# A two-layer decoder trunk with expert tables: the first table's rows are requested one group ahead of the second's

### What does this kernel compute?

```python
def peer_ffn(xn, w_query, subkeys, u_tbl, v_tbl):      # 2 chunks of 128 tokens, 8 heads, top 16
    ...
        q = (xc @ w_query).reshape(C, PEER_HEADS, 2, PEER_KEY_DIM)
        s = jnp.einsum('chpd,hpnd->chpn', q, subkeys).astype(jnp.float32)
        s1, i1 = lax.top_k(s[:, :, 0], PEER_TOPK)
        s2, i2 = lax.top_k(s[:, :, 1], PEER_TOPK)
        ...
        top_s, top_c = lax.top_k(cand, PEER_TOPK)
        idx = (...)                                     # one of 16384 experts, 16 per token and head
        gate = jax.nn.softmax(top_s, axis=-1)
        act = jax.nn.gelu(jnp.einsum('chkd,cd->chk', u_tbl[idx], xc).astype(jnp.float32), approximate=False)
        coef = (gate * act).astype(xc.dtype)
        return jnp.einsum('chk,chkd->cd', coef, v_tbl[idx])
```

### What does the change do?

GpSimd now issues u(0), v(0), u(1), then in turn one v row of group 1 and one u row of group 2, then u(K) before v(K-1) for every later group, in turn again for u(63) and v(62), and v(63) last. The other engines follow: TensorE combines group K-1 in slot K from group 2 on; ScalarE makes the diagonals of K-1 around the gelu of K; VectorE makes a group's coefficients after the search for the next experts and after the slot's mixer work, and adds a finished chunk's sums after the search instead of before it. The second table's indices get a third buffer.

```diff
@@ -437,7 +437,7 @@
         picked = sb("picked", [P, 2, TOPK])
         expert_f = sb("expert_f", [P, TOPK])
         expert = [sb(f"expert{b}", [P, TOPK], U32) for b in range(2)]
-        expert_v = [sb(f"expert_v{b}", [P, TOPK], U32) for b in range(2)]
+        expert_v = [sb(f"expert_v{b}", [P, TOPK], U32) for b in range(3)]
         top = [sb(f"top{b}", [P, TOPK]) for b in range(2)]
         negmax = sb("negmax", [P, 2])
         gate = [sb(f"gate{b}", [P, TOPK]) for b in range(2)]
@@ -476,6 +476,10 @@
         v_row = [rows[:, U_SLOTS + j, :] for j in range(V_SLOTS)]
         flat = rows[:, :, :].rearrange("p s d -> p (s d)")
         first_gain = v_row[6]
+
+        FIRST_LATE = GROUPS
+        LAST_GROUP = GROUPS * STEPS - 1
+
         w_place = [wring[:, j] for j in range(W_RING)] + [
             flat[:, j * KT * COLS:(j + 1) * KT * COLS].rearrange("p (k n) -> p k n", n=COLS) for j in range(W_EARLY)]
         assert W_EARLY * KT * COLS == (U_SLOTS + V_SLOTS) * D
@@ -681,45 +685,67 @@
                 k = g * GROUP + j
                 nc.gpsimd.indirect_dma_start(
                     v_row[j], None, v_table,
-                    bass.IndirectOffsetOnAxis(ap=expert_v[n % 2][:, k:k + 1], axis=0)).then_inc(v_landed[j], 16)
-
-            def first_group():
-
-                early_weights_used(0)
-                pool.wait_ge(expert_ready, 1)
-                for j in range(GROUP):
-                    if j % 2 == 0 and j:
-                        early_weights_used(j)
-                    gather_u(0, 0, j)
-                for j in (6, 7, 0, 1, 2, 3, 4, 5):
-                    if j == 6:
-                        pool.wait_ge(first_near, 1)
-                        pool.sem_inc(slot_clear, 1)
-                        pool.wait_ge(expert_v_ready, 1)
-                    if j % 2 == 0:
-                        early_weights_used(U_SLOTS + j)
-                    gather_v(0, 0, j)
-
-            def gather_group(n, g):
-
-                K = GROUPS * n + g
+                    bass.IndirectOffsetOnAxis(ap=expert_v[n % 3][:, k:k + 1], axis=0)).then_inc(v_landed[j], 16)
+
+            def experts_of(K):
+
                 if K == 1:
                     pool.wait_ge(expert_ready, 2)
-                elif g == 0:
-                    pool.wait_ge(expert_ready, n + 2)
+                elif K % GROUPS == 0:
+                    pool.wait_ge(expert_ready, K // GROUPS + (2 if K else 1))
+
+            def second_experts_of(K):
+
+                if K % GROUPS == 0:
+                    pool.wait_ge(expert_v_ready, K // GROUPS + 1)
+
+            def first_row(K, j):
+
+                n, g = divmod(K, GROUPS)
+                if K:
+                    pool.wait_ge(dot_done, GROUP * (K - 1) + j + 1)
+                elif j % 2 == 0:
+                    early_weights_used(j)
+                gather_u(n, g, j)
+
+            def second_row(K, j):
+
+                n, g = divmod(K, GROUPS)
+                if j % 2 == 0:
+                    if K:
+                        pool.wait_ge(v_used, TWOS * (K - 1) + j // 2 + 1)
+                    else:
+                        early_weights_used(U_SLOTS + j)
+                        if j == V_SLOTS - 2:
+                            pool.wait_ge(first_near, 1)
+                            pool.sem_inc(slot_clear, 1)
+                gather_v(n, g, j)
+
+            def first_rows(K):
+                experts_of(K)
                 for j in range(GROUP):
-                    pool.wait_ge(dot_done, GROUP * (K - 1) + j + 1)
-                    gather_u(n, g, j)
-                if g == 0:
-                    pool.wait_ge(expert_v_ready, n + 1)
-                for j in range(GROUP):
-                    if j % 2 == 0:
-                        pool.wait_ge(v_used, TWOS * (K - 1) + j // 2 + 1)
-                    gather_v(n, g, j)
-
-            first_group()
-            for K in range(1, GROUPS * STEPS):
-                gather_group(K // GROUPS, K % GROUPS)
+                    first_row(K, j)
+
+            def second_rows(K):
+                second_experts_of(K)
+                for j in range(GROUP) if K else (6, 7, 0, 1, 2, 3, 4, 5):
+                    second_row(K, j)
+
+            first_rows(0)
+            second_rows(0)
+            first_rows(1)
+            experts_of(FIRST_LATE)
+            for j in range(GROUP):
+                second_row(FIRST_LATE - 1, j)
+                first_row(FIRST_LATE, j)
+            for K in range(FIRST_LATE + 1, LAST_GROUP):
+                first_rows(K)
+                second_rows(K - 1)
+            second_experts_of(LAST_GROUP - 1)
+            for j in range(GROUP):
+                first_row(LAST_GROUP, j)
+                second_row(LAST_GROUP - 1, j)
+            second_rows(LAST_GROUP)
 
 
         @block.tensor
@@ -971,10 +997,11 @@
                             last.then_inc(v_used, 1)
                     last.then_inc(v_used, 1)
 
-            def combine_pair(i):
-                for b in range(2):
-                    for g in range(GROUPS):
-                        combine(2 * i + b, b, g)
+            def combine_in_slot(K):
+
+                if K != FIRST_LATE:
+                    n, g = divmod(K if K < FIRST_LATE else K - 1, GROUPS)
+                    combine(n, n % 2, g)
 
             def transpose_subkeys(layer, quarters=range(2 * HEADS // 4)):
                 raw = weights_of("subkeys", layer).rearrange("p k n -> p (k n)")
@@ -1204,7 +1231,7 @@
 
 
             for t in range(SLOTS):
-                combine(t // GROUPS, (t // GROUPS) % 2, t % GROUPS)
+                combine_in_slot(t)
                 score_first = t in SCORED and TURNED.get(t) != SCORED[t]
                 if score_first:
                     score_asked(*SCORED[t])
@@ -1233,23 +1260,20 @@
 
             for c in range(CH):
                 for t in range(SLOTS):
-                    n = HEADS * (1 + c) + t // GROUPS
-                    combine(n, n % 2, t % GROUPS)
+                    combine_in_slot(SLOTS * (1 + c) + t)
                     mixer_slot(c, t)
-            first = (STEPS - HEADS) // 2
-            combine(2 * first, 0, 0)
+            first = SLOTS * (1 + CH)
+            combine_in_slot(first)
             query_pair(1, 2)
-            combine(2 * first, 0, 1)
+            combine_in_slot(first + 1)
             turn_pair(1, 2)
             score_pair(1, 2)
             query_pair(1, 3)
-            combine(2 * first + 1, 1, 0)
+            combine_in_slot(first + 2)
             turn_pair(1, 3)
             score_pair(1, 3)
-            combine(2 * first + 1, 1, 1)
-            for i in range(first + 1, STEPS // 2 - 1):
-                combine_pair(i)
-            combine_pair(STEPS // 2 - 1)
+            for K in range(first + 3, GROUPS * STEPS + 1):
+                combine_in_slot(K)
             assert taken[0] == len(fills) and halved[0] == len(halves)
 
 
@@ -1334,10 +1358,23 @@
             def weigh(n, b, g):
 
                 ks = slice(g * GROUP, (g + 1) * GROUP)
+                K = GROUPS * n + g
+                early = GROUP if K == LAST_GROUP else GROUP // 2
+                if K > FIRST_LATE:
+                    diagonals(K - 1, range(early))
                 act.wait_ge(dot_done, TOPK * n + ks.stop)
                 nc.scalar.activation(gelu[b][:, ks], dots[b][:, ks], ACT.Gelu).then_inc(gelu_done, 1)
-                act.wait_ge(coef_ready, GROUPS * n + g + 1)
-                for j in range(GROUP):
+                if K > FIRST_LATE and early < GROUP:
+                    diagonals(K - 1, range(early, GROUP))
+                if K < FIRST_LATE:
+                    diagonals(K, range(GROUP))
+
+            def diagonals(K, js):
+
+                n, g = divmod(K, GROUPS)
+                b = n % 2
+                act.wait_ge(coef_ready, K + 1)
+                for j in js:
                     k = g * GROUP + j
                     if (n, k) in ((STEPS - 1, TOPK - 2), (STEPS - 1, TOPK - 1)):
                         act.wait_ge(v_used, HEAD_TWOS * (n - 1) + HEAD_TWOS)
@@ -1620,6 +1657,7 @@
             for i in range(first + 1, STEPS // 2 - 1):
                 weigh_pair(i)
             weigh_pair(STEPS // 2 - 1, last=True)
+            diagonals(GROUPS * STEPS - 1, range(GROUP))
             nc.scalar.preload_act_table_set("natural_log_exp_and_others")
             for half in range(2):
                 cols = slice(half * D // 2, (half + 1) * D // 2)
@@ -1716,10 +1754,10 @@
                     for j in range(2):
                         yield slice(i * HP, (i + 1) * HP), slice(k0 + j, k1, 2), slice(j * HP, (j + 1) * HP), slice(k0 + i, k1, 2)
 
-            def experts_by_halves(b, layer):
+            def experts_by_halves(n, layer):
 
                 for to, rows, tokens, ks in halves_of(0, TOPK):
-                    last = nc.vector.tensor_scalar(expert_v[b][to, rows], expert_f[tokens, ks], float(layer * EXPERTS), None, ALU.add)
```

(19 more changed lines are left out.)

### What does the profiler show before the change?

One profiled execution on the slowest core, in us unless ns is written; L12 is line 12 of the kernel. 1 busy time (PEld: TensorE's weight loads), 2 busy tenths in 40 slices (PEclk: granted clock), 3 DMA queues, 4 the chain that ended last, 5 costly groups with the idle time before them and its releaser, 6 DMA issues.

```text
span 1553.1 us, 13591 instructions
## 1 busy us (share of the span) xinstructions
PE 1026.5 (66%) x4216; PEld 469.3 (30%) x4216; DVE 1035.8 (67%) x2716; ACT 397.5 (26%) x920; POOL 974.6 (63%) x1041
## 2 busy tenths in 40 slices
PE   9998867664745767736675678787757774444444
PEld 8984422221212332212221334333212221111111
DVE  3367667775777474837676747377778677767674
ACT  1122132222222323223321232333222332112122
POOL 0067757766776664756666664467757767777772
PEclk9999988788978887878887798988979787766667
DMA  9699999999999999999999999999999999999996
GB/s 329 201 339 391 406 406 409 408 406 403 409 409 407 398 404 403 380 406 406 406 406 405 391 401 402 397 377 409 406 406 409 409 410 409 410 409 409 409 409 240
DMA packets 194636, 607.57 MB, mean 391 GB/s; under 512 B 17596, under 2 KB 44292, under 8 KB 194564
## 3 DMA queue, kind: packets, MB, share of 16 engines
q0 software_dynamic: 147456, 536.94, 87.3%
q1 hardware_dynamic: 46976, 69.73, 12.7%
q10 hardware_dynamic: 132, 0.04, 0.0%
HBM read 605.59 MB, written 1.05 MB: 391 GB/s over the span
## 4 chain that ended last, share of the span: by engine, by line
DMA 32%; POOL 20%; PE 19%; DVE 13%; issue 9%; ACT 6%; DVEq 0%; POOLq 0%; ACTq 0%
DMA rows<-in_peer_v,expert_v 16%; DMA rows<-in_peer_u,expert 15%; POOL rows L682 12%; POOL rows L675 8%; DVE rows L1820 7%; PE sums L967 7%; PE banks L783 4%; PE banks L799 4%; DVE coef L1837 1%; ACT soft_diag L1346 1%; PE sums L792 1%; DMA wring<-in_attn_w_q 1%; ACT L1364 0%; PE banks L775 0%; PE banks L792 0%
## 5 line engine op out<-in xcount | busy, mean ns | idle before, releaser
L967 PE MATMUL sums<-rows,soft_diag 128*64 128x512 f32 x2048 | 576.9, 717 | 454.5 <-ACT soft_diag L1346 454.0
L1820 DVE SCALAR_TENSOR_TENSOR rows<-rows,xn_near 128x1024 f32<-128x1024 f32 x512 | 612.6, 1219 | 252.7 <-DMA rows<-in_peer_u,expert 240.8
L682 POOL DMA_INDIRECT rows<-in_peer_v,expert_v x512 | 491.1, 959 | 293.1 <-PE sums L967 155.0
L675 POOL DMA_INDIRECT rows<-in_peer_u,expert x512 | 480.9, 939 | 260.8 <-issue 125.3
L967 PEld LDWEIGHTS sums<-rows,soft_diag 128*64 128x64 f32 x2048 | 161.1, 163 | 845.6 <-ACT soft_diag L1346 545.4
L1346 ACT ACTIVATE soft_diag<-stacked,coef 128x64 f32<-128x64 f32 x512 | 160.7, 343 | 368.9 <-DMA rows<-in_peer_v,expert_v 296.2
L1338 ACT ACTIVATE gelu<-dots 128x8 f32<-128x8 f32 x64 | 13.3, 208 | 447.6 <-DVE rows L1820 445.7
L799 PE MATMUL banks<-wring,xT 128*128 128x512 f32 x160 | 75.7, 626 | 3.7 <-DMA wring<-in_attn_w_q 3.7
L1837 DVE SCALAR_TENSOR_TENSOR coef<-gelu,gate_inv,gate 64x4 f32<-64x4 f32 x256 | 56.6, 221 | 21.6 <-ACT gelu L1338 17.8
L1885 DVE SCALAR_TENSOR_TENSOR soft_diag<-banks,soft_diag 128x512 f32<-128x512 f32 (+1 forms) x8 | 7.7, 958 | 94.4 <-ACT soft_diag L1367 94.4
L783 PE MATMUL banks<-xT,rows 128*128 128x128 f32 x448 | 51.1, 276 | 1.7 <-DVE keyT L1939 0.9
(11 more groups left out here) (230 smaller groups left out, 956.2 us busy)
## 6 DMA issues: line engine op xcount, KB each, us to landing
wring<-in_w_kv SPq DMA_DIRECT2D x14, 1024.0 KB, 16.7
rows<-in_peer_u,expert POOLq DMA_INDIRECT x512, 15.2
rows<-in_peer_v,expert_v POOLq DMA_INDIRECT x512, 14.4
wkept<-in_peer_w_query SPq DMA_DIRECT2D x8, 1024.0 KB, 13.7
rows<-in_conv_w_in SPq DMA_DIRECT2D x7, 1024.0 KB, 12.0
wring<-in_peer_w_query SPq DMA_DIRECT2D x7, 1024.0 KB, 12.0
wring<-in_attn_w_q SPq DMA_DIRECT2D x7, 1024.0 KB, 16.5
wkept<-in_conv_w_out SPq DMA_DIRECT2D x4, 1024.0 KB, 12.2
```

What stands on the lines that cost most here:

```text
L675: nc.gpsimd.indirect_dma_start(u_row[j], None, u_table, bass.IndirectOffsetOnAxis(ap=expert[n % 2][:, k:k + 1], axis=0)).then_inc(u_landed ...
L682: nc.gpsimd.indirect_dma_start(v_row[j], None, v_table, bass.IndirectOffsetOnAxis(ap=expert_v[n % 2][:, k:k + 1], axis=0)).then_inc(v_land ...
L967: last = nc.tensor.matmul(sums[side * HP:(side + 1) * HP, half, :], diag[:, g * GROUP + j, :], v_row[j][:, half * 512:(half + 1) * 512], s ...
L1820: nc.vector.scalar_tensor_tensor(out=u_row[j], in0=u_row[j], scalar=1.0, in1=xn_near[:, :, :].rearrange("p a d -> p (a d)"), op0=ALU.mult, ...
```

### How long did it take before?

| | before |
|---|---|
| time, median of 3 runs | 1553.87 us (1553.73 to 1554.3) |
| the profiled execution: time, span | 1554.82 us, 1553.1 us |
| busy: TensorE, VectorE, GpSimd, ScalarE | 66%, 67%, 63%, 26% |
| mean DMA rate over the span | 391 GB/s |
| moved in all; by the row transfers | 607.57 MB; 536.94 MB |
| from issue to landing, median: u row, v row | 15.2 us, 14.4 us |
| GpSimd, one indirect DMA issued every | 1.24 us (0.94 us and a gap of 0.30 us) |

### What was expected?

The prediction took transfers, not an engine, to bound the kernel nearly everywhere: 1553.9 us, less 5 us won in the attention slots, plus 1 us given back at the start, made about 1550 us; range 1544 to 1557 us.

### Did it help?

Slower: a run takes 0.6% more time than it did.

The changed kernel takes 1563.04 us (median of 8 runs, 1562.39 to 1564.54), the kernel before 1553.93 us in the same runs: a ratio of 1.006 (1.0049 to 1.0071), 9.1 us slower. The profiled execution took 1565.05 us, with a span of 1563.3 us against 1553.1 us.

The account below looks back on a forecast made before the run.

Parts of the forecast that it names:

- the attention's dips: Stretches at 600 to 680 and 1000 to 1040 us lack 7 us of transfers together; 5 us counted as won.
- 1 us for the start: At the start, v rows of group 1 wait for experts: 6.5 us of late issue, mostly hidden, charged 1 us.
- A filled queue hides most: At the start, transfers already queued cover most of the 6.5 us of late issue; 1 us charged.
- one that nearly empties the queue: GpSimd's 11.6 us wait for TensorE's sums nearly empties a queue whose transfers land about 15 us after issue.
- the late issue: Group 1's v rows, formerly issued from 115.36 us, need experts written at 121.90 us: 6.5 us late, 1 us charged.
- the late addition: At each chunk change sums are added some 13 us later and may hold VectorE once; together under 1 us.
- I count 5 of the 7 us as won: In the attention slots, taking coefficients out of the chain behind GpSimd's v-buffer waits wins 5 of 7 us missing.
- The forecast's own rival: Start delay reaches transfers in full and attention's dips stay: about 1559 us; chance given for any slower result 0.17.
- the start's delay in full: Rival's first piece: the 6.5 us of late issue at the start reaches the transfers in full.
- dips that stay because of TensorE's mixer work: Rival's second piece: the attention's dips stay because TensorE's own mixer work makes them.
- the search, put at about 11 us: Between a group's last u row and next v row, 16 transfers (about 20 us) cover the search of about 11 us.
- a chunk's sums, put some 13 us later: At each chunk change the sums are added some 13 us later; cost together under 1 us.

### Why was the prediction wrong?

The forecast was 1550 us (range 1544 to 1557): 1553.9 us, less 5 us won in the attention's dips, plus 1 us for the start. The time was 1563.0 us, 9.1 us slower than before.

**The main cause.** The opening of the new order makes the loss, in two parts. Put alone into the kernel before, with no lead anywhere, the opening (v rows of group 1 wait for the experts of step 1 and go out in turn with the u rows of group 2) gave 1563.9 us, about the same as the whole change (1563.0 us). With both parts mended and the lead kept, the kernel took 1555.5 us. First part: the wait alone, in the kernel before, cost 6.5 us. Second part: moving the query work ahead of the sums of group 1 in the changed kernel won 4.3 us. Sending, on top of that, half of the v rows of group 1 ahead of the wait won another 3.3 us, and 1.5 us remained over the kernel before.

**"A filled queue hides most" of the 6.5 us of late issue, 1 us charged.** This step failed: v rows of group 1 now wait for experts that are written 6.5 us after these rows used to go out, and the forecast let the queue of transfers already issued cover nearly all of it. The profile page's median of 15.2 us from issue to landing was taken for the opening. There the queue is short. In the kernel before, the rows issued from 100 to 114 us landed after 7.1 us and 6.1 us:

```profile
rows<-in_peer_u,expert POOLq DMA_INDIRECT x8, 7.1
rows<-in_peer_v,expert_v POOLq DMA_INDIRECT x3, 6.1
```

(view: DMA issues in that window; count, median us from issue to landing). Of these some 5 us seem to be there with no queue at all: the kernel's first u rows, sent when nothing else of them was under way, landed after 5.0 us (the two issued from 78 to 82 us). The rate of 380 and 367 GB/s at 110 to 130 us, where the middle of the kernel moves 409, said the same: the opening had no reserve. As an estimate: in the changed kernel the rows issued from 100 to 114 us landed after 7.9 us, so some 3 us of its stop of 8.7 us could be hidden, and 5.6 us more transfers than before are missing at 110 to 130 us. The kernel before shows the other side too. A stop of 11.6 us, until 955.9 us, left the rate at 399 to 404 GB/s, because more was under way. The rows issued from 934 to 944 us landed after 22.6 us, and weight loads moved 1.58 MB beside them from 944 to 956 us. The forecast had named this stop as one that nearly empties the queue.

In the changed kernel GpSimd issued a row at 112.51 us and the next at 122.16 us. Windows of 2 us show the rate run on for about 4.5 us, fall to nothing, and pass 350 GB/s again from 126 us on, some 4 us after the next issue (window, length, busy us of PE, PEld, DVE, ACT, POOL, PE clock, DMA share, GB/s):

```profile
116.00:118.00 2.00, 2.00 (x12) 0.72 (x10) 1.93 (x10) 0.00 (x0) 0.00 (x0) 1.00 0.78 313
118.00:120.00 2.00, 2.00 (x10) 0.43 (x6) 1.90 (x7) 0.00 (x0) 0.00 (x0) 1.00 0.12 49
120.00:122.00 2.00, 2.00 (x19) 1.98 (x18) 1.85 (x7) 0.00 (x0) 0.00 (x0) 1.00 0.00 0
122.00:124.00 2.00, 2.00 (x20) 2.00 (x19) 1.94 (x6) 0.04 (x1) 0.94 (x1) 1.00 0.23 29
124.00:126.00 2.00, 2.00 (x20) 2.00 (x20) 2.00 (x3) 1.97 (x4) 1.62 (x2) 1.00 0.82 264
126.00:128.00 2.00, 2.00 (x20) 2.00 (x20) 2.00 (x5) 1.34 (x2) 1.39 (x3) 1.00 0.95 352
```

The Trainium skill, "DMA: Bandwidth & Descriptors", section on the anatomy of one DMA on the GpSimd path, says that the DMA engines never wait on a semaphore and that the wait is held by the issuing sequencer. The trace agrees: the wait of 8.7 us is on GpSimd, and the DMA share falls to 0.61 behind it.

**Only the late issue and the late addition were counted as given back.** The second part of the loss stood in the sum at nothing, without a reason. Sending v rows and u rows in turn stretches the arrival of one group's v rows from about 10 to about 20 us. The traces show every engine taking up its work in the order of its program, so what stands behind the last diagonal or the last sum of that group moves too: queries on TensorE from 142.5 to 155.9 us, the search on VectorE after a wait of 12.6 us, the first u row of group 4 after a wait of 13.4 us. The v rows issued just before that wait landed after 8.9 us, so the queue could not hide it, and 6.5 us of transfers were missing. With the lead begun at group 5 the same happened on ScalarE with a norm behind the diagonals (14.8 us of waiting, 1561.7 us); begun at group 53, where no such work is left, it cost nothing (1552.5 us).

**"I count 5 of the 7 us as won."** The forecast took 7 us of missing transfers at 600 to 680 and 1000 to 1040 us to come from coefficients that TensorE's sums wait for. They were not won. At 1000 to 1040 us the rate fell from 370 to 340 GB/s, while 600 to 680 us won 2.3 us. In the deepest dip GpSimd still waits 8.9 us for the sums (10.8 us before). TensorE is seen to be on mixer matmuls until 1010 us and goes straight to the sums, with no idle time between:

```profile
1006.56 3.60 PE L825 MATMUL banks<-wring,xT 128*128 128x512 f32 x8
1010.09 7.09 PE L993 MATMUL sums<-rows,soft_diag 128*64 128x512 f32 x32
```

The coefficients, which the change takes out of the chain, are not what the sums wait for there. The trace of the kernel before showed nearly the same: mixer matmuls until 1008.6 us, then 0.54 us without work:

```profile
1009.18 7.09 PE L967 MATMUL sums<-rows,soft_diag 128*64 128x512 f32 x32 [0.54 <-ACT soft_diag L1346]
```

The dip got deeper although this wait got shorter. The likely reason is a shorter queue ahead of it: the u rows issued from 994 to 1004 us landed after 11.6 us, before after 15.3 us, and GpSimd had stopped for 5.6 us until 977.0 us, for TensorE's sums, where the kernel before had no such stop. The 2.3 us won at 600 to 680 us are not the lead's. The same windows of the kernel before with the changed opening alone, which has no lead, read alike, while its dip at 1000 to 1040 us did not get deeper:

```profile
600.00:640.00 40.00, 26.91 (x104) 10.50 (x100) 30.69 (x82) 14.19 (x28) 25.78 (x28) 0.92 1.03 408
640.00:680.00 40.00, 25.42 (x96) 8.95 (x96) 23.40 (x67) 13.88 (x29) 27.43 (x30) 0.82 1.03 398
1000.00:1040.00 40.00, 32.77 (x123) 16.19 (x122) 27.46 (x77) 12.21 (x26) 21.95 (x23) 0.88 0.99 375
```

At 1000 to 1040 us the four kernels without the lead there moved 370 to 383 GB/s, the four with it 337 to 353. From 960 to 1120 us, a stretch that holds the whole dip in all of them, it was 398 or 399 GB/s without and 388 to 392 with the lead: some 3 us lost by it there. The kernel with the mended opening is 1.5 us over the kernel before (ratio 1.0 to 1.0019, hardly clear of noise), so the lead over the other groups is worth nothing or a little less; which of its stops makes the dip deeper was not tested.

**The forecast's own rival.** It had both pieces, the start's delay in full and dips that stay because of TensorE's mixer work, at 1559 us. By its own numbers that is 1553.9 + 6.5 = 1560.4 us, and either lies outside its range of 1557 us at most. Both pieces came true; only the second part of the opening was missing from it. Two smaller terms were also sized too large, and no term of the sum hung on them: the search, put at about 11 us, takes 8.9 us in the trace of the kernel before (154.9 to 163.8 us), and a chunk's sums, put some 13 us later, are added 11.3 us later.

**What was right.** The kernel is bound by its transfers: away from its end, missing transfers were lost time (9.8 us late at the 113th transfer, 9.1 us in the time). The late addition of a chunk's sums (469.9 in place of 458.6 us, for one) made VectorE wait three times some 2.5 us, and no long stop of GpSimd came of it. The closing turn, where GpSimd now waits 9.3 us for v buffers, costs nothing. The transfers do lack 5 us there (328 and 283 GB/s at 1510 to 1530 us), but less work is left behind them: its last row is issued 14.1 us before the end of the span instead of 24.6 us, and the changed kernel is about as late at the end (10.2 us) as at the 961st transfer (11.0 us).

### What carries over to other kernels?

When transfers bound a kernel, a change of their order is judged first at its joints (start, turn, end), with the queue depth read there and not from the profile page's median: here a stop of 8.7 us with rows landing after 7 to 8 us cost 6.5 us of time, because by the estimate above some 5 us of the landing time are no queue. Where engines take up their work in program order, as they do here, spreading a group's loads delays all work that stands behind its last use, on every engine; begin the new order where nothing stands behind it. Before counting on a dip, look at what the engine that ends the wait was busy with: here it was mixer matmuls, which the change left as they were.

### What did the runs show that was not expected?

- The time from issue to landing of a 512 KB row transfer is 7.1 us near 105 us and about 16 us from 400 to 600 us in one and the same kernel; the first two, with none ahead of them, took 5.0 us. By this estimate only what lies above some 5 us is queue and can hide a stop: one of 8.7 us cost 6.5 us near 120 us, one of 11.6 us near 950 us, where landing took 22.6 us and weight loads filled in, did not show in the rate.
- One added wait on GpSimd (8.7 us) cost 6.5 us of 1554 us, and from there to the end little of it came back (the transfers stayed 4 to 6 us late): between the dips the stretches already move 402 to 410 GB/s. The Trainium skill, "DMA: Bandwidth & Descriptors", section on bandwidth, gives 425 GB/s for one 16 MB transfer issued from GpSimd; the stretches of 40 us of these runs stayed at 411 GB/s or less with rows of 4 KB. No run here has a transfer of that size, so the page's figure itself is not tested.
- A stop of 8.4 us of GpSimd at the very end of the order was free: the kernel with the lead in its last 11 groups took 1552.5 us against 1554.0 us before (ratio 0.999, 0.998 to 0.9999), and was as far ahead before the lead began.
